# Moving key group K1 ahead of value group V0 in the order of input projections of a hybrid-attention decoder step

## The chip, the cores and the metric

The kernel runs as one program on the 8 cores of one Trainium2 chip. Every core holds 32 of the 256 prompt tokens and one of the 8 decode sequences (8 new tokens), 40 rows in all, and streams the whole weight set through its own SBUF. The time is device microseconds (us) of the slowest core. The profile is one execution, read on its slowest core (core 4).

## The reference, cut to what matters

One layer: an input projection gives queries, keys and values of a sliding-window attention with sinks (A) and of three dilated attentions (B), and two gates; the two attention outputs go through their own branch matrices, are gated, projected, normalised and followed by a squared-ReLU MLP.

```python
h = jnp.einsum('bsd,de->bse', x, w_in)
qa, ka, va, qb, kb, vb, ga, gb = jnp.split(h, _col_splits(), axis=-1)
qa = rope(qa.reshape(N, S, A_Q_HEADS, HEAD_DIM), pos).reshape(N, S, A_KV_HEADS, A_GROUP, HEAD_DIM)
...
kb = rope(kb.reshape(N, S, nbh, HEAD_DIM), pos).reshape(N, S, N_B_GROUPS, B_HEADS, HEAD_DIM)
vb = vb.reshape(N, S, N_B_GROUPS, B_HEADS, HEAD_DIM)
...
o_a, _ = banded_window_attn(qa, ka, va, 1, a_sinks[l])
for g, (win, dil) in enumerate(B_PATTERNS):
    o, lse = banded_window_attn(qb[:, :, g, :, None, :], kb[:, :, g], vb[:, :, g], dil)
...
br_a = jnp.einsum('bse,ed->bsd', o_a.reshape(N, S, A_Q_W), w_branch_a)
br_b = jnp.einsum('bse,ed->bsd', o_b, w_branch_b)
mix = jnp.einsum('bsd,de->bse', ga * br_a + gb * br_b, w_out)
h = layer_norm(ALPHA * x + mix, ln1_g, ln1_b)
u = jnp.square(jax.nn.relu(jnp.einsum('bsd,df->bsf', h, w_ff1) + b_ff1))
f = jnp.einsum('bsf,fd->bsd', u, w_ff2) + b_ff2
return layer_norm(ALPHA * h + f, ln2_g, ln2_b)
```

## The kernel before

**The ring of weights.** All weights are cut into chunks of 1 MB (128 x 2048 fp32), numbered c0, c1, ... in the order in which they are used. SyncE loads chunk c into slot c % 10 of `raw` (L285). It waits first until TensorE has finished chunk c-10 (`chunk_done`), so that at most ten chunks are under way or waiting. TensorE takes the chunks in order, and each engine has a program written out chunk by chunk in one loop over c.

**Groups.** `PROJ` lists the groups of chunks of the input projection, four chunks each (KA two). Q are queries, K keys, V values, G gates. Q0 is c0 to c3, and in the order before Q3 is c26 to c29, Q4 c30 to c33, V0 c34 to c37, K1 c38 to c41, K2 c42 to c45, V1 c46 to c49, V2 c50 to c53. There are three kinds of chunk on TensorE:

- an ordinary one (`product`, L916): eight matmuls for the core's own 40 rows;
- a paired one (`paired`, L927 and L928; K1 and V1): sixteen matmuls, since it computes the same columns also for the 32 rows of a partner core (`xp`);
- a wide one (`wide`, L941, L942, L947; KA, K0 and V0): the eight of L916 and 24 more for the 224 rows of all other cores. ScalarE first makes a rounded copy of the chunk (`split_high`, `whi`, L577), VectorE the rest that is left (`split_low`, `wlo`, L835).

**Banks.** Group number i of the list adds up its own rows in PSUM bank 0 (i even) or 3 (i odd). A paired or wide group puts the other rows into the next bank, a wide one into the next two.

**Rope.** Rows of Q and K are rotated on VectorE as jobs (`rotate`, L676, L677, L678, L693; each waits for the one before). `ROTATE_AT` says at which chunk a job stands in VectorE's program. ("own") is the core's 40 rows, ("A") and ("B") are the other rows, which VectorE reads directly in PSUM. A job adds one to `roped`. One chunk later in TensorE's program the job's result is transposed (`turn`, L991), four chunks later ScalarE copies it out (`turn_out`).

**What a group waits for.** A group's first matmul on TensorE waits for its chunk, for `folded` (the sum of the group two places ahead has left the bank) and, where the group uses the other rows' banks, for those that used them before. For the last:

```python
done = [g for g in OTHERS if ORDER[g] < i]
if any(g in COPIED for g in done):
    pe.wait_ge(others_copied, sum(g in COPIED for g in done))
rotated = [JOB[g, ROPED[g]] for g in done if g in ROPED and (i - ORDER[g]) % 2 == 0]
if rotated:
    pe.wait_ge(roped, max(rotated) + 1)
```

`ROPED` holds the last job that reads the other rows: B for KA and K0, A for K1. At one chunk number VectorE's program has the split of a wide chunk first, then a fold, then a rope job:

```python
if c in WIDE:
    split_low(WIDE.index(c))
...
if c in ROTATE_AT:
    rotate(JOB[ROTATE_AT[c]])
```

**Keys of the cache.** When V0 is done, GpSimd's queue loads the cached keys (`kvc`, 2304 KB, L323), which lie over the rows that V0 read. Six to fourteen chunks behind V0, nine of its blocks are transposed on TensorE (`turn_keys`, L1004), copied by ScalarE (L431) and stored by GpSimd. Scores and softmax stand from c53 on, the other projections, the MLP and its weights behind them.

Of the kernel before, what the change touches and what calls it, by code (L numbers as in the profile page):

```python
# [44 lines left out]
EPS = 1e-5  # L45


PROJ = [("Q", 0), ("KA", 0), ("Q", 1), ("K", 0), ("G", 0), ("Q", 2), ("G", 1), ("Q", 3), ("Q", 4), ("V", 0), ("K", 1), ("K", 2),
        ("V", 1), ("V", 2)] + [("G", g) for g in range(2, 8)]
BRANCH = [(k, n) for n in range(4) for k in ("BA", "BB")]  # L50
OUT = [("O", n) for n in range(4)]
FEED = [("F1", 0)] + [g for f in range(1, NF) for g in (("F1", f), ("F2", f - 1))] + [("F2", NF - 1)]
GROUPS = PROJ + BRANCH + OUT + FEED
NCHUNK_OF = {"Q": 4, "KA": 2, "K": 4, "V": 4, "G": 4, "BA": 2, "BB": 1, "O": 4, "F1": 4, "F2": 4}
FIRST, LAST, CHUNKS = {}, {}, []
for group in GROUPS:
# [17 lines left out]

ORDER = {group: i for i, group in enumerate(PROJ)}

# [3 lines left out]
    FIRST[("Q", 1)] + 3: (("KA", 0), "A"), FIRST[("Q", 1)] + 4: (("KA", 0), "B"), FIRST[("K", 0)] + 3: (("Q", 1), "own"),  # L80
    FIRST[("G", 0)] + 3: (("K", 0), "own"), FIRST[("Q", 2)]: (("K", 0), "A"),
    FIRST[("Q", 2)] + 1: (("K", 0), "B"), FIRST[("G", 1)] + 3: (("Q", 2), "own"),
    FIRST[("Q", 4)] + 3: (("Q", 3), "own"), FIRST[("V", 0)] + 3: (("Q", 4), "own"),
    FIRST[("K", 2)] + 3: (("K", 1), "own"), FIRST[("V", 1)]: (("K", 1), "A"), FIRST[("V", 1)] + 3: (("K", 2), "own"),
}
JOBS = [ROTATE_AT[c] for c in sorted(ROTATE_AT)]
SLOT = {job: c for c, job in ROTATE_AT.items()}
# [40 lines left out]
def program(nc, a, o):  # L128
    ctx = ExitStack()
    with ctx:  # L130
# [93 lines left out]
        def acc_bank(group):  # L224

            kind, n = group
            if kind == "O":
                return (2, 5, 0, 3)[n]
            return {"BA": (0, 3), "BB": (1, 4), "F1": (0, 1)}.get(kind, (0, 3))[
                (ORDER[group] if group in ORDER else n) % 2]  # L230
# [137 lines left out]
        def _(act):  # L368
# [133 lines left out]
            def shift_branches(n):  # L502
# [3 lines left out]
                else:  # L506
                    act.wait_ge(folded, len(PROJ) - 1 + n)
                act.activation(tmp_lo[0:NO, n % 2], bank[acc_bank(("BA", n))][LO:M], ACT.Copy)
# [31 lines left out]
            def shift_out(n):  # L540
                act.wait_ge(chunk_done, LAST[("O", n)] + 1)
                if n >= 2:
                    act.wait_ge(folded, len(PROJ) + n - 1)
                else:
# [13 lines left out]
            def shift_down(n):  # L558
                act.wait_ge(chunk_done, CHUNKS.index((("F2", NF - 1), n)) + 1)
                act.wait_ge(folded, len(PROJ) + 4 + n - 1)  # L560
                if n == 3:
# [9 lines left out]
            def split_high(j):  # L571
                c = WIDE[j]
                act.wait_ge(loaded[c % RAW], 16 * (c // RAW + 1))
                if j >= 1:
                    act.wait_ge(hi_used, j)
                    act.wait_ge(lo_done, j)
                act.activation(whi[:], raw[:, c % RAW], ACT.Copy).then_inc(hi_done, 1)  # L577
# [3 lines left out]
            for c in range(NC):  # L581
# [3 lines left out]
                if c in WIDE:  # L585
                    split_high(WIDE.index(c))
                for group in PROJ:
                    if c == LAST[group] + FOLD:
# [789 lines left out]
```

## Time and profile before

| what | us |
|---|---|
| median of 3 runs (lowest, highest) | 807.74 (805.48, 832.12) |
| the profiled execution's own time | 806.5 |
| its span on core 4, the slowest | 804.6 |
| spans of the eight cores | 796.8 to 804.6 |
| TensorE busy in the span | 607.9 |
| VectorE, ScalarE, GpSimd busy | 117.6, 100.6, 29.6 |
| moved by DMA | 261.05 MB |

The span runs from the first instruction to the last on that core; 1.9 us of the profiled execution's time lie around it. Busy time of an engine is the sum over the whole span, so it hides that the work differs by stage; the stages are read from timelines and from windows of time.

### The profile page before, as it was taken

The page shows a single profiled execution, that of the slowest core. Times are in us where ns is not written, and L with a number is a line of the kernel's source. Part 1 is how long each engine was busy: PE and PEld are TensorE (multiplying, and loading weights), DVE is VectorE, ACT ScalarE, POOL GpSimd, SP SyncE. Part 2 cuts the span into 40 slices and gives each one's busy share as a digit, 9 for nine tenths or more (in the row PEclk, how much of TensorE's full clock was granted, in tenths as well). Part 3 has the DMA queues.
Part 4 walks back from the last instruction along what each step waited for, and adds up shares of the span by engine and source line. Part 5 has one row for each costly group of instructions (what it writes and reads, how often), then busy time and mean ns, then how long its engine had stood idle before and what let it go on. Part 6 is the DMA issues. An engine that isn't in the chain of part 4 may idle for free.

```text
span 804.6 us, 6816 instructions; the slowest of 8 cores (796.8 to 804.6 us)
## 1 busy us (share of the span) xinstructions
PE 607.9 (76%) x2868; PEld 226.1 (28%) x2868; DVE 117.6 (15%) x214; ACT 100.6 (13%) x183; POOL 29.6 (4%) x80
## 2 busy tenths in 40 slices
PE   3598996999949998679796866666666666567664
PEld 0355431643314442232232321112211212122221
DVE  0352511322114201211210000000000000000004
ACT  1322111211322232102200000000000000000000
POOL 5000000001120020000000000000000000000000
PEclk9899999999969999999989999999999999999998
DMA  9999999999999999999999999999999999999991
GB/s 278 341 344 225 339 328 334 349 331 341 326 307 335 321 306 328 331 343 343 338 340 334 343 345 337 339 342 340 342 340 336 342 340 340 336 343 340 341 323 44
DMA packets 36950, 261.05 MB, mean 324 GB/s; under 512 B 4536, under 2 KB 4592, under 8 KB 6776
## 3 DMA queue, kind: packets, MB, share of 16 engines
q1 hardware_dynamic: 34472, 247.87, 91.8%
q0 software_dynamic: 2448, 12.74, 5.2%
q8 instruction: 23, 0.38, 0.2%
q14 instruction: 7, 0.06, 0.0%
HBM read 255.08 MB, written 7.73 MB: 327 GB/s over the span
## 4 chain that ended last, share of the span: by engine, by line
DMA 60%; PE 35%; issue 2%; DVE 1%; ACT 1%; SPq 0%; ACTq 0%
DMA s_raw<-in_w_dram 56%; PE psum L916 18%; DMA s_raw<-in_x_oth_dram 3%; PE psum L928 3%; PE psum L941 3%; PE psum L942 2%; PE psum L947 2%; PE psum L1043 1%; PE psum L1103 1%; PE psum L927 1%; PE psum L1162 1%; PE psum L1004 1%; PE psum L991 1%; ACT s_whi L577 0%; PE psum L1070 0%
## 5 line engine op out<-in xcount | busy, mean ns | idle before, releaser
L916 PE MATMUL psum<-s_raw,s_actT 128*40 128x512 f32 (+2 forms) x1088 | 263.7, 611 | 93.9 <-DMA s_raw<-in_w_dram 85.9
L916 PE MATMUL psum<-s_raw,s_uT 128*40 128x512 f32 (+1 forms) x512 | 123.4, 599 | 56.1 <-DMA s_raw<-in_w_dram 55.3
L916 PEld LDWEIGHTS psum<-s_raw,s_actT 128*40 128x40 f32 (+1 forms) x1088 | 73.4, 130 | 255.0 <-issue 143.3
L916 PEld LDWEIGHTS psum<-s_raw,s_uT 128*40 128x40 f32 (+1 forms) x512 | 30.3, 126 | 134.8 <-issue 134.4
L818 DVE TENSOR_TENSOR s_scratch<-psum,s_vecs 128x160 f32<-128x160 f32 x16 | 5.2, 325 | 362.0 <-PE psum L1214 362.0
L556 ACT ACTIVATE s_ue<-psum 104x512 f32<-104x512 f32 x16 | 9.6, 597 | 363.7 <-PE psum L916 363.7
L916 PE MATMUL psum<-s_raw,s_mT 128*40 128x512 f32 x128 | 30.7, 598 | 6.3 <-DMA s_raw<-in_w_dram 5.3
L941 PE MATMUL psum<-s_whi,s_xol 128*112 128x512 f32 (+1 forms) x96 | 33.7, 365 | 2.2 <-ACT s_whi L577 2.2
L942 PE MATMUL psum<-s_whi,s_xoh 128*112 128x512 f32 (+1 forms) x96 | 32.8, 355 | 0.0
L835 DVE TENSOR_TENSOR s_wlo<-s_raw,s_whi 128x2048 fp32r<-128x2048 f32 x10 | 22.9, 2291 | 50.5 <-ACT s_whi L577 50.5
L916 PE MATMUL psum<-s_raw,s_oT 128*40 128x512 f32 x96 | 22.8, 597 | 9.8 <-DMA s_raw<-in_w_dram 9.7
L927 PE MATMUL psum<-s_raw,s_xp 128*64 128x512 f32 x64 | 28.7, 596 | 1.8 <-DVE s_vnat L661 1.8
L928 PE MATMUL psum<-s_raw,s_actT 128*40 128x512 f32 x64 | 28.6, 595 | 0.0
L577 ACT ACTIVATE s_whi<-s_raw 128x2048 fp32r<-128x2048 f32 x10 | 19.1, 1911 | 55.6 <-PE psum L942 42.8
L941 PEld LDWEIGHTS psum<-s_whi,s_xol 128*112 128x112 f32 x96 | 16.7, 174 | 13.1 <-issue 6.1
L947 PE MATMUL psum<-s_wlo,s_xoh 128*112 128x512 f32 (+1 forms) x96 | 20.3, 357 | 0.0
L1214 PEld LDWEIGHTS psum<-s_sel,s_ue 104*128 104x128 f32 x128 | 15.5, 191 | 12.6 <-issue 12.6
L942 PEld LDWEIGHTS psum<-s_whi,s_xoh 128*112 128x112 f32 x96 | 16.7, 174 | 3.2
L1214 PE MATMUL psum<-s_sel,s_ue 104*128 104x40 f32 x128 | 17.4, 285 | 0.0
L947 PEld LDWEIGHTS psum<-s_wlo,s_xoh 128*112 128x112 f32 x96 | 15.1, 175 | 3.7
L380 ACT ACTIVATE s_tmp_lo<-psum 40x512 f32<-40x512 f32 (+1 forms) x16 | 9.2, 578 | 43.1 <-PE psum L916 19.9
L916 PEld LDWEIGHTS psum<-s_raw,s_mT 128*40 128x40 f32 x128 | 7.3, 116 | 26.0 <-issue 18.1
(218 smaller groups left out, 340.5 us busy)
## 6 DMA issues: line engine op xcount, KB each, us to landing
s_raw<-in_w_dram SPq DMA_DIRECT2D x233, 1024.0 KB, 28.9
s_kvc<-in_kT_b_dram POOLq DMA_DIRECT2D x1, 2304.0 KB, 16.1
s_kvc<-in_v_b_dram POOLq DMA_DIRECT2D x1, 2304.0 KB, 14.8
out_keep_b_dram<-in_cache_b_dram POOLq DMA_DIRECT2D x1, 2048.0 KB, 19.3
s_raw<-in_x_oth_dram SPq DMA_DIRECT2D x2, 896.0 KB, 23.7
out_keep_b_dram<-s_kvc POOLq DMA_DIRECT2D x7, 256.0 KB, 19.4
out_keep_b_dram<-s_mask_sb POOLq DMA_DIRECT2D x4, 256.0 KB, 8.5
s_raw<-in_w_dram SPq DMA_DIRECT2D x2, 512.0 KB, 25.8
```

The costliest lines, as they stand in the source:

```text
L380: act.activation(tmp_lo[0:NO, i % 2, 0:width], src[LO:M, 0:width], ACT.Copy).then_inc(lo_copied, 1)
L556: act.activation(ue[0:M, f % 2], bank[acc_bank(("F1", f))][0:M], ACT.Copy).then_inc(u_out, 1)
L577: act.activation(whi[:], raw[:, c % RAW], ACT.Copy).then_inc(hi_done, 1)
L835: dve.tensor_tensor(wlo[:], raw[:, c % RAW], whi[:].bitcast(F32), ALU.subtract).then_inc(lo_done, 1)
L916: mm = pe.matmul(out[low:low + x.shape[-1], 0:cols], x, w[:, t], start=first and t < 2, stop=last and t >= tiles - 2)
L927: pe.matmul(other[0:LO], xp[:, kt + t], w[:, t], **flags)
L928: mm = pe.matmul(out[LO:M], actT[:, kt + t, 0:NO], w[:, t], **flags)
L941: pe.matmul(out, xol[:, kt + t, some], hi[:, t], start=first and t == 0, stop=False)
L942: mm = pe.matmul(out, xoh[:, kt + t, some], hi[:, t], start=False, stop=False)
L947: mm = pe.matmul(out, xoh[:, kt + t, some], lo[:, t], start=False, stop=last and t == tiles - 1)
L991: mm = pe.transpose(bank[6 + j % 2][:, rows * t:rows * t + rows], src[:, P * t:P * t + P], ident[0:rows, 0:rows])
L1214: mm = pe.matmul(bank[2 + f % 2][:, NO * t:NO * t + NO], ue[0:M, f % 2, P * t:P * t + P], sel[0:M], start=True, stop=True)
```

## The change

K1 moves from behind V0 to the place of Q3; Q3 and Q4 move back, Q3 in front of V0 and Q4 behind it. In the new order K1 is c26 to c29, Q3 c30 to c33, V0 c34 to c37 as before, Q4 c38 to c41; all other groups keep their chunks. The launch code lays out the weights by the same list.

```diff
-PROJ = [("Q", 0), ("KA", 0), ("Q", 1), ("K", 0), ("G", 0), ("Q", 2), ("G", 1), ("Q", 3), ("Q", 4), ("V", 0), ("K", 1), ("K", 2),
+PROJ = [("Q", 0), ("KA", 0), ("Q", 1), ("K", 0), ("G", 0), ("Q", 2), ("G", 1), ("K", 1), ("Q", 3), ("V", 0), ("Q", 4), ("K", 2),
...
-    FIRST[("Q", 4)] + 3: (("Q", 3), "own"), FIRST[("V", 0)] + 3: (("Q", 4), "own"),
-    FIRST[("K", 2)] + 3: (("K", 1), "own"), FIRST[("V", 1)]: (("K", 1), "A"), FIRST[("V", 1)] + 3: (("K", 2), "own"),
+    FIRST[("Q", 3)] + 3: (("K", 1), "own"), FIRST[("V", 0)]: (("K", 1), "A"),
+    FIRST[("V", 0)] + 3: (("Q", 3), "own"), FIRST[("K", 2)] + 3: (("Q", 4), "own"), FIRST[("V", 1)] + 3: (("K", 2), "own"),
```

VectorE around the start of V0, before: after the fold of gate G1 come the fold of Q3 (L661), its rope, and then the splits of V0's chunks (L835).

```order
L661 TENSOR_TENSOR s_gates<-psum,s_tmp_lo 40x512 [waits lo_copied]
L661 TENSOR_TENSOR s_nat<-psum,s_tmp_lo 40x512 [waits roped,lo_copied]
L676 TENSOR_TENSOR s_ra<-s_nat,s_rope 40x512 [waits roped,folded]
L677 TENSOR_TENSOR s_rb<-s_nat,s_rope 40x8x32
L678 TENSOR_TENSOR s_rb<-s_nat,s_rope 40x8x32
L693 TENSOR_TENSOR s_rout<-s_ra,s_rb 40x512 [waits rope_mul,turned]
L835 TENSOR_TENSOR s_wlo<-s_raw,s_whi 128x2048 [waits chunk_done,hi_done] x3
```

The same place on VectorE in the change: K1's own rows stand where Q3's stood, and the job of K1's other rows (32x512, read from PSUM) stands between the split of V0's first chunk and those of the next two.

```order
L659 COPY s_nat<-s_tmp_lo 40x512 [waits roped,lo_copied]
L676 TENSOR_TENSOR s_ra<-s_nat,s_rope 40x512 [waits roped,folded]
L677 TENSOR_TENSOR s_rb<-s_nat,s_rope 40x8x32
L678 TENSOR_TENSOR s_rb<-s_nat,s_rope 40x8x32
L693 TENSOR_TENSOR s_knat<-s_ra,s_rb 40x512 [waits rope_mul,turned]
L835 TENSOR_TENSOR s_wlo<-s_raw,s_whi 128x2048 [waits chunk_done,hi_done]
L676 TENSOR_TENSOR s_ra<-psum,s_rope 32x512 [waits roped]
L677 TENSOR_TENSOR s_rb<-psum,s_rope 32x8x32
L678 TENSOR_TENSOR s_rb<-psum,s_rope 32x8x32
L693 TENSOR_TENSOR s_rout<-s_ra,s_rb 32x512 [waits rope_mul,turned]
L835 TENSOR_TENSOR s_wlo<-s_raw,s_whi 128x2048 [waits chunk_done,hi_done] x2
```

So a job of four instructions that stood behind K2 and at V1's first chunk now stands inside V0's splits. Before, V0's first matmul on TensorE waited for job 8 of the rope (K0's B, long past); K1 is now two places ahead of V0, both are odd, and both use bank 4 for other rows, so that V0's first matmul waits for K1's A, job 11.

TensorE at the end of V0, before: the last wide matmuls (L947), then K1's first pair, which waits for the copies of V0's other rows (`others_copied`).

```order
L947 MATMUL psum<-s_wlo,s_xoh 112x512 [waits lo_done]
L947 MATMUL psum<-s_wlo,s_xoh 112x512 x7
L927 MATMUL psum<-s_raw,s_xp 64x512 [waits loaded8,others_copied,folded]
L928 MATMUL psum<-s_raw,s_actT 40x512
L927 MATMUL psum<-s_raw,s_xp 64x512
```

The same place in the change:

```order
L947 MATMUL psum<-s_wlo,s_xoh 112x512 [waits lo_done]
L947 MATMUL psum<-s_wlo,s_xoh 112x512 x7
L916 MATMUL psum<-s_raw,s_actT 64x512 [waits loaded8,folded]
L916 MATMUL psum<-s_raw,s_actT 40x512
L916 MATMUL psum<-s_raw,s_actT 64x512
```

Q4's ordinary chunks stand there now, and they wait for no copy of the other rows.

## Rows read from the trace of the kernel before

**Rows 1.** The page: DMA share in 40 slices (tenths), the chain by engine.

```profile
DMA  9999999999999999999999999999999999999991
...
DMA 60%; PE 35%; issue 2%; DVE 1%; ACT 1%; SPq 0%; ACTq 0%
```

**Rows 2.** Stretches: length; busy PE, PEld, DVE, ACT, POOL; PEclk, DMA share, GB/s.

```profile
137.00:169.00 32.00, 31.05 (x134) 18.67 (x132) 11.71 (x9) 8.66 (x8) 0.00 (x0) 1.00 0.99 344
...
306.00:790.00 484.00, 341.49 (x1522) 106.35 (x1521) 31.05 (x66) 29.01 (x52) 1.01 (x2) 0.99 0.99 336
```

**Rows 3.** TensorE in order of time (start, us): c27, c33, c34; idle in brackets.

```profile
116.68 1.93 PE L916 MATMUL psum<-s_raw,s_actT 128*64 128x512 f32 x8
...
135.24 1.93 PE L916 MATMUL psum<-s_raw,s_actT 128*64 128x512 f32 x8 [1.50 <-DMA s_raw<-in_w_dram]
137.93 1.92 PE L916 MATMUL psum<-s_raw,s_actT 128*64 128x512 f32 x8 [0.76 <-DMA s_raw<-in_w_dram]
```

**Rows 4.** ScalarE in order of time: the rounded copy of c34.

```profile
137.82 1.91 ACT L577 ACTIVATE s_whi<-s_raw 128x2048 fp32r<-128x2048 f32 x1 [12.75 <-DMA s_raw<-in_w_dram]
```

**Rows 5.** VectorE in order of time: K0's last rope job, c34's split, K1's A job.

```profile
57.60 0.41 DVE L690 TENSOR_TENSOR s_rout<-s_ra,s_rb 112x256 f32<-112x256 f32 x1
...
139.76 2.29 DVE L835 TENSOR_TENSOR s_wlo<-s_raw,s_whi 128x2048 fp32r<-128x2048 f32 x1 [11.80 <-ACT s_whi L577]
...
188.40 0.68 DVE L676 TENSOR_TENSOR s_ra<-psum,s_rope 32x512 f32<-32x512 f32 x1
...
189.84 0.68 DVE L693 TENSOR_TENSOR s_rout<-s_ra,s_rb 32x512 f32<-32x512 f32 x1
```

**Rows 6.** TensorE: K0's first chunk; V0's end, K1's first pair, K2, first keys.

```profile
58.12 1.92 PE L916 MATMUL psum<-s_raw,s_actT 128*64 128x512 f32 x8
...
166.79 2.02 PE L947 MATMUL psum<-s_wlo,s_xoh 128*112 128x512 f32 x8
170.65 0.61 PE L927 MATMUL psum<-s_raw,s_xp 128*64 128x512 f32 x1 [1.84 <-DVE s_vnat L661]
...
184.91 3.61 PE L916 MATMUL psum<-s_raw,s_actT 128*40 128x512 f32 x16
188.45 0.66 PE L1004 MATMUL psum<-s_ident,s_kvc 128*128 128x128 f32 x4
```

**Rows 7.** TensorE at its two long idle times: 222.7 to 233.1, 396.3 to 399.8.

```profile
233.05 3.62 PE L1162 MATMUL psum<-s_mask_sb,s_copies 8*32 8x512 f32 x8 [10.33 <-issue]
236.60 3.68 PE L916 MATMUL psum<-s_raw,s_actT 128*64 128x512 f32 x8
...
399.76 2.01 PE L1197 MATMUL psum<-s_ident,s_r 40*128 40x40 f32 x16 [3.51 <-DVE s_r L795]
```

**Rows 8.** Busy time in the stretches around those two idle times.

```profile
222.00:245.00 23.00, 12.67 (x40) 3.12 (x36) 4.03 (x14) 4.22 (x10) 5.74 (x31) 0.70 0.99 320
396.00:412.00 16.00, 11.51 (x48) 4.99 (x48) 6.19 (x13) 0.89 (x2) 0.00 (x0) 0.68 1.00 339
```

**Rows 9.** Loads of c45 and c46, each with its time of issue and to landing.

```profile
L285 SPq DMA_DIRECT2D s_raw<-in_w_dram x1: 328/328/328, 153.6 to 153.6; - x1
DMA to landing us min/median/max: 18.2/18.2/18.2
...
L285 SPq DMA_DIRECT2D s_raw<-in_w_dram x1: 328/328/328, 161.2 to 161.2; - x1
DMA to landing us min/median/max: 17.0/17.0/17.0
```

**Rows 10.** The page's DMA issues: KB each, median us from issue to landing.

```profile
s_kvc<-in_kT_b_dram POOLq DMA_DIRECT2D x1, 2304.0 KB, 16.1
...
s_xs<-in_x_own_dram SPq DMA_DIRECT2D x1, 320.0 KB, 3.6
```

**Rows 11.** The 74 weight loads issued from 60 to 330 us.

```profile
L285 SPq DMA_DIRECT2D s_raw<-in_w_dram x74: 327/328/328, 65.8 to 327.7; - x74
DMA to landing us min/median/max: 11.9/21.5/30.0
```

## The prediction

> **What bounds the kernel now.** I read the page first, then its stretches, then the engines around the moved groups. The DMA engines are busy in nine tenths or more of every slice but the last, and loads are 60% of the chain that ended last [rows 1]. In V0's stretch and behind the attention the DMA share is 0.99 at 336 to 344 GB/s, while TensorE is busy for 31.05 of 32 us in the first and for 341.49 of 484 us in the second [rows 2]. So the time is that of the stream of weights. TensorE matters only where it is so late that the ten slots of the ring stay full of unused chunks and the stream runs dry. The question for any change of order is therefore not what an engine saves, but whether the stream is empty at some moment, and for how long.
>
> How near it is to that: from 60 to 330 us a load takes 11.9 to 30.0 us from issue to landing [rows 11]. The first load of the kernel, with nothing ahead of it, takes 3.6 us for 320 KB [rows 10]; the other 704 KB of a chunk at 336 GB/s add 2.1 us, so a chunk alone would take 5.7 us. Even the quickest load had about 6 us of other transfers in front of it; the stream never ran dry there. At V0 it is near. A wide chunk takes some 7.7 us on TensorE (V0's four go from 137.93 to 166.79 + 2.02 = 168.8 [rows 3, 6]), and 1 MB lands every 3.1 us. c45 is issued at 153.6 and lands at 171.8; c46 is issued at 161.2 [rows 9], c47 when V0's last chunk is done, at 168.8. When c47 is issued, about 3 us of c45 are left and then c46. That is the slack of V0: 171.8 - 161.2 = 10.6 us for c46, and for c47 some 6 us.
>
> **The change, part by part.**
>
> K1 in front of V0. Before, TensorE waits for loads there: from c27's start at 116.68 to c34's at 137.93 are 21.25 us, seven chunks take 7 x 1.93 = 13.5, so 7.7 us are idle [rows 3]. K1 behind V0 took from 170.65 to 184.91, 14.3 us with one transpose [rows 6], against 4 x 1.93 = 7.7 of Q3: 6.5 us more. That fits into the idle time; c33 lands when it did, at 135.24, and TensorE is done with it at 137.2 in both orders. Cost nothing; if the idle time were gone, up to 6.5 us of TensorE.
>
> V0's first matmul. It now waits for K1's A job, since K1 and V0 use the same bank for other rows. In VectorE's program this job stands behind the split of V0's first chunk, and the split needs the chunk itself. So what ran side by side comes one after the other: c34 lands at 137.8; ScalarE's copy takes 1.91 us from 137.82 [rows 4]; VectorE's split 2.29 us from 139.76, to 142.05; the job, as it ran before, from 188.40 to 189.84 + 0.68, 2.1 us [rows 5]. `roped` comes at 144.2 and TensorE starts c34 at 144.25 in place of 137.93: 6.3 us later, after 7 us of idleness. Nothing hides it, because TensorE has caught up with the stream. The profile has one place of the same build, K0's start behind KA's B job: that job ends at 57.60 + 0.41 = 58.01 and K0's first matmul starts at 58.12 [rows 5, 6]; there TensorE was late anyhow.
>
> The clock behind the idle time. After 10.33 us of idleness, and also after 3.51 us [rows 7], TensorE ran at the lower of its two clock levels: eight matmuls took 3.68 us in place of 1.93, and the granted clock was 0.70 over the 23 us around the one and 0.68 over the 16 us around the other [rows 8]. At half rate that makes 23 x 0.30 / 0.5 = 13.8 us and 16 x 0.32 / 0.5 = 10.2 us. Of the first, from 233.05 to 240.3 at least fell on matmuls, 7.2 us; of the second at least 10.2 - 3.5 = 6.7. Seven us of idleness lie between the two, so I expect the fall, for about 8 us of V0, which costs half, 4 us. Bounds: 0, if the clock holds, and 5.1, half of 10.2.
>
> V0's end. 6.3 + 4 us, and 0.4 us for the transposes of the A job, which now stand inside V0 (an estimate from K1's 14.3 us, which hold one such step beside 16 pairs). V0 ends at 168.8 + 10.7 = 179.5 (175.5 without the fall), its third chunk at 161.2 + 10.7 = 171.9 (167.9).
>
> The stream behind V0. c45 is issued 10 us later than before, at 164, and still lands at 171.8. c46 can only be issued at 171.9, when nothing is left. An emptied stream costs the gap and the start: 3.6 us for 320 KB alone against 1.0 at 336 GB/s, so 2.6 [rows 10]. c46 lands at 171.9 + 5.7 = 177.6, and c47 and the cached keys are issued at 179.5: 1.9 us more and again 2.6. Sum 0.1 + 2.6 + 1.9 + 2.6 = 7.2 us in which nothing moves. Bounds per start: 0, since a part of the 2.6 may lie behind the last byte, and 2.6; I take 2.6, from the only load that ran alone. The Trainium skill (DMA: Bandwidth & Descriptors, section "Anatomy of one DMA — SWDGE (gpsimd) path") puts the fixed cost of a transfer at some 2.0 us, most of it the receipt at the end; by it an estimate of the sum is 0.1 + 2.0 + 1.9 + 2.0 = 6.0. The row stands nearer to this kernel. Without the fall only c47 comes late, at 175.5 behind c46's landing at 174.9: 0.6 + 2.6 = 3.2 us.
>
> Q4 behind V0 and the wait that goes. K1's wait for the copies of V0's other rows, 1.84 us [rows 6], is gone, and Q4 takes 7.7 us where wait and K1 took 184.91 - 168.8 = 16.1. This gain of 8.4 us on TensorE is not kept: the first transpose of the cached keys needs their load, which starts when V0 is done and takes 16.1 us [rows 10]. Before, TensorE got there at 188.45, 19.6 us behind V0 [rows 6]; now it would be there after 7.7 + 3.6 = 11.3 us and waits some 5 us for the load. The keys start 16.4 us behind V0's end, at 195.9, 7.4 us later than before, as late as the stream. So both go on at their old distance. If the clock falls once more in that wait, 4 us are lost on TensorE, inside the 6 us that the quickest load had to spare [rows 11]. Queued behind the late keys are ScalarE's copies and GpSimd's stores and mask load, which keep their distance to TensorE too.
>
> The rest. The moved rope jobs, folds and transposes are as many as before and run beside matmuls; GpSimd's copies of Q4's rows stand behind the mask load as they did. Behind 306 us only the stream counts, so 7.2 us lost are 7.2 us at the end. Against the profiled execution's own time this gives 806.5 + 7.2 = 813.7; the median of the runs is 1.2 us above that execution, so I say 814 for the change.
>
> **The rivals.**
>
> 1. The wait is there and the clock holds: 3.2 us, 809.7. For it: seven idle us would follow 20 us and more of dense work, K1 and Q3. Against: both idle times above ended at half rate, the shorter was 3.51 us.
>
> 2. Not slower: the wait is covered, since TensorE comes to V0 late. It would have to be 6.3 us late; it has 7.7 - 6.5 = 1.2 us to spare instead. Then V0 ends as before and the 8.4 us on TensorE buy nothing, since the stream is full at V0 already: 805 to 808. A true gain would need a stream that runs dry today, and the shares of 0.99 leave a few tenths of a us for that.
>
> 3. Slower by more than 2%, one mechanism: the lower clock lasts through V0. V0's 30.9 us become 62, it ends near 206, and the stream stands from 172 on but for single loads, 30 us or more: 838. It decides once the half rate holds for more than some 25 us; the rows show 10.2 and 13.8 in all, under dense work after the wait, which speaks against it.
>
> **How the numbers follow.** Forecast, wait with a fall of the clock, 810.5 to 818: 0.64. Rival 1, 808 to 810.5: 0.18. Rival 2, 805 to 808: 0.12. Rival 3: 0.03. The same mechanism, but with a second emptying in the attention, 818 to 822: 0.03. The range 806 to 820 leaves out rival 3, a part of rival 2 and the upper edge. A measurement of this kernel tells about 2%, 16 us, from no change; almost all cases lie within it: faster 0.02, same 0.94, slower 0.04.
>
> **What would show it.** On TensorE an idle time of about 7 us ahead of c34, ended by VectorE's rope (L693), and then eight matmuls of L916 in 3.7 us; K1's chunks from 114 to 129 without idle time; V0's end near 179.5 (175.5 if the clock holds); loads c46 and c47 that take under 7 us or find a DMA share clearly under 0.99 between 168 and 185; a wait of about 5 us ahead of the first L1004; the rate behind 306 us unchanged. Wrong it would be if TensorE started c34 at once, or if the stream stayed full although V0 ended 10 us later; then something other than the ring's slots sets when a load runs.

## The result, and the profile after

The change took 820.99 us in the median of four runs (816.05 to 828.14), the kernel before 808.08 in the rounds shown beside it; ratio 1.0185, 95% interval 1.0152 to 1.0218. The forecast was 814 in a range from 806 to 820, so the direction held and the time lies 1 us above the range. A median here is over all runs; a ratio leaves out executions in which one die was clearly slower than the other at a lower clock, or the time lay well above the kernel's fastest. In three of the four runs of the change two to four cores had a mean granted clock of 0.92 to 0.94, where the others had 0.96 to 0.97, and the slowest core, which sets the time, was one of these. The fourth run, without such a core, took 816.05. The profile after shows what lies behind the lower mean: a granted clock of 0.81 for a time. So the cores have to be read apart.

The spans of the eight cores in the profile after, with their mean granted clock:

```profile
core 0: 810.4 us, clock 0.959
core 1: 806.4 us, clock 0.962
core 2: 816.3 us, clock 0.937
core 3: 819.4 us, clock 0.935
core 4: 808.0 us, clock 0.962
core 5: 804.2 us, clock 0.963
core 6: 809.0 us, clock 0.959
core 7: 808.8 us, clock 0.960
```

Six cores end 2 to 9 us later than in the profile before, cores 2 and 3 some 20 us. First the six. Core 4 is the core of all rows of before, so its stages compare directly. Its end does not: it is only 3.4 us later, while the span of one core differs by several us from run to run of the same kernel (core 4 of the kernel before had spans of 800.2 to 810.1 in sixteen runs of the third group below). So the price is read from means over cores. TensorE at V0's start, at V0's end, and at the first cached keys (start, us; idle in brackets), answering to [rows 3, 6]:

```profile
145.10 3.64 PE L916 MATMUL psum<-s_raw,s_actT 128*64 128x512 f32 x8 [7.03 <-DVE s_rout L693]
...
176.46 2.02 PE L947 MATMUL psum<-s_wlo,s_xoh 128*112 128x512 f32 x8
...
196.32 1.11 PE L1004 MATMUL psum<-s_ident,s_kvc 128*128 128x128 f32 x4 [6.89 <-DMA s_kvc<-in_kT_b_dram]
```

VectorE there, answering to [rows 5]: c34's split, then the last instruction of K1's A job.

```profile
140.67 2.29 DVE L835 TENSOR_TENSOR s_wlo<-s_raw,s_whi 128x2048 fp32r<-128x2048 f32 x1 [6.31 <-ACT s_whi L577]
...
144.32 0.68 DVE L693 TENSOR_TENSOR s_rout<-s_ra,s_rb 32x512 f32<-32x512 f32 x1
```

TensorE is idle for 7.03 us until the A job has ended (144.32 + 0.68 = 145.0), then starts V0 at 145.10 and takes 3.64 us for eight matmuls, the lower of its two levels. V0 ends at 178.5 in place of 168.8, and the cached keys keep TensorE waiting for 6.89 us. Behind that wait the clock is at its lower level once more: four transposes take 1.11 us, where they took 0.66 before [rows 6].

The loads of c45, c46 and c47 on core 4, answering to [rows 9], each with its issue and its time to landing:

```profile
L285 SPq DMA_DIRECT2D s_raw<-in_w_dram x1: 328/328/328, 162.9 to 162.9; - x1
DMA to landing us min/median/max: 8.2/8.2/8.2
...
L285 SPq DMA_DIRECT2D s_raw<-in_w_dram x1: 328/328/328, 170.9 to 170.9; - x1
DMA to landing us min/median/max: 5.3/5.3/5.3
...
L285 SPq DMA_DIRECT2D s_raw<-in_w_dram x1: 328/328/328, 178.5 to 178.5; - x1
DMA to landing us min/median/max: 9.0/9.0/9.0
```

c46 is issued at 170.9, while c45 is landing (171.1), and lands at 176.2; from there to the issue of c47 at 178.5 the ring has nothing under way. Before, c45 and c46 took 18.2 and 17.0 us, behind others [rows 9]. The same hole in stretches of time on core 4 (length; busy PE, PEld, DVE, ACT, POOL; PEclk, DMA share, GB/s; the short stretches lie inside the long ones):

```profile
137.00:170.00 33.00, 25.97 (x107) 14.79 (x104) 9.40 (x8) 7.12 (x5) 0.00 (x0) 0.90 0.93 324
168.00:170.00 2.00, 2.00 (x10) 1.49 (x9) 0.00 (x0) 0.90 (x1) 0.00 (x0) 1.00 0.13 53
170.00:172.00 2.00, 2.00 (x10) 0.84 (x10) 0.95 (x1) 1.55 (x4) 0.00 (x0) 1.00 0.02 8
170.00:180.00 10.00, 10.00 (x44) 5.43 (x42) 4.92 (x6) 3.01 (x7) 0.56 (x1) 1.00 0.29 107
176.00:178.00 2.00, 2.00 (x10) 1.54 (x9) 0.00 (x0) 0.00 (x0) 0.00 (x0) 1.00 0.00 0
178.00:180.00 2.00, 2.00 (x11) 0.52 (x9) 0.68 (x1) 1.46 (x3) 0.56 (x1) 1.00 0.00 0
...
306.00:790.00 484.00, 347.49 (x1538) 109.29 (x1537) 31.06 (x66) 30.31 (x54) 1.01 (x2) 0.99 1.00 340
```

From 170 to 180 us the DMA engines were busy for 0.29 of the time; before, the share was 0.99 in V0's stretch and behind 306 us [rows 2]. They stand almost still from 168 us, 3 us before c45 has landed, to 172, and again from 176 to 180. Behind 306 us the rate is no lower than before (340 against 336 GB/s).

Now core 3, and core 4 in the same stretches for comparison. First core 3, then core 4:

```profile
155.00:190.00 35.00, 35.00 (x136) 19.12 (x134) 9.05 (x9) 8.01 (x13) 0.56 (x1) 0.81 0.66 222
...
258.00:314.00 56.00, 56.00 (x314) 23.54 (x315) 13.69 (x40) 11.59 (x38) 5.38 (x10) 0.81 0.81 263
```

```profile
155.00:190.00 35.00, 34.43 (x156) 17.98 (x155) 12.82 (x14) 8.66 (x15) 0.56 (x1) 1.00 0.71 241
...
258.00:314.00 56.00, 56.00 (x353) 24.64 (x349) 9.96 (x23) 15.93 (x37) 5.39 (x10) 1.00 1.00 329
```

Core 3's clock stands at 0.81 from V0 through the attention. In the attention TensorE is busy all the time on both cores. At 0.81 it is too slow for the stream, which empties a second time: the DMA share is 0.81 against 1.00, and the fourteen loads issued there take 9.0 us in the median to landing against 15.5 on core 4. 56 us x 0.19 = 10.6 us are lost there, about what core 3 ends later than core 4, 11.4 us.

### The profile page after: what moved, and what is told of

Its sections match the earlier page's. It is cut to its first block, busy times and chain, and to the rows that moved or that the text cites. A ratio compares the mean times of both kernels' runs of the same rounds, so it can differ in the third digit from the quotient of the medians.

```text
span 819.4 us, 6815 instructions; the slowest of 8 cores (804.2 to 819.4 us)
## 1 busy us (share of the span) xinstructions
PE 633.6 (77%) x2868; PEld 237.4 (29%) x2868; DVE 117.5 (14%) x214; ACT 100.7 (12%) x183; POOL 29.6 (4%) x80
## 4 chain that ended last, share of the span: by engine, by line
DMA 60%; PE 35%; issue 2%; DVE 1%; ACT 1%; SPq 0%; ACTq 0%; DVEq 0%
DMA s_raw<-in_w_dram 54%; PE psum L916 19%; DMA s_raw<-in_x_oth_dram 3%; PE psum L941 3%; PE psum L942 2%; DMA s_kvc<-in_kT_b_dram 2%; PE psum L947 2%; PE psum L928 2%; PE psum L1043 1%; PE psum L1103 1%; PE psum L1004 1%; PE psum L1162 1%; ACT s_whi L577 1%; PE psum L991 1%; PE psum L1070 1%
## 5 line engine op out<-in xcount | busy, mean ns | idle before, releaser
L916 PE MATMUL psum<-s_raw,s_actT 128*40 128x512 f32 (+2 forms) x1088 | 277.1, 639 | 90.1 <-DMA s_raw<-in_w_dram 77.1
L916 PE MATMUL psum<-s_raw,s_uT 128*64 128x512 f32 (+1 forms) x512 | 123.6, 599 | 54.7 <-DMA s_raw<-in_w_dram 54.3
L916 PEld LDWEIGHTS psum<-s_raw,s_actT 128*40 128x40 f32 (+1 forms) x1088 | 76.7, 134 | 256.0 <-issue 151.0
L916 PEld LDWEIGHTS psum<-s_raw,s_uT 128*64 128x64 f32 (+1 forms) x512 | 30.6, 126 | 133.0 <-issue 132.6
L941 PE MATMUL psum<-s_whi,s_xol 128*112 128x512 f32 (+1 forms) x96 | 36.4, 389 | 2.4 <-ACT s_whi L577 2.4
L942 PE MATMUL psum<-s_whi,s_xoh 128*112 128x512 f32 (+1 forms) x96 | 35.3, 378 | 0.0
L927 PE MATMUL psum<-s_raw,s_xp 128*64 128x512 f32 x64 | 31.8, 650 | 0.0
L928 PE MATMUL psum<-s_raw,s_actT 128*40 128x512 f32 x64 | 31.7, 647 | 0.0
L835 DVE TENSOR_TENSOR s_wlo<-s_raw,s_whi 128x2048 fp32r<-128x2048 f32 x10 | 22.9, 2291 | 55.0 <-ACT s_whi L577 41.8
L941 PEld LDWEIGHTS psum<-s_whi,s_xol 128*112 128x112 f32 x96 | 18.6, 194 | 14.6 <-issue 8.2
L947 PE MATMUL psum<-s_wlo,s_xoh 128*112 128x512 f32 (+1 forms) x96 | 21.2, 368 | 0.0
L942 PEld LDWEIGHTS psum<-s_whi,s_xoh 128*112 128x112 f32 x96 | 18.6, 194 | 3.3
L1214 PEld LDWEIGHTS psum<-s_sel,s_ue 104*128 104x128 f32 x128 | 15.5, 191 | 12.6 <-issue 12.6
L947 PEld LDWEIGHTS psum<-s_wlo,s_xoh 128*112 128x112 f32 x96 | 15.8, 182 | 3.8
```

Source lines behind the costliest of these rows:

```text
L835: dve.tensor_tensor(wlo[:], raw[:, c % RAW], whi[:].bitcast(F32), ALU.subtract).then_inc(lo_done, 1)
L916: mm = pe.matmul(out[low:low + x.shape[-1], 0:cols], x, w[:, t], start=first and t < 2, stop=last and t >= tiles - 2)
L927: pe.matmul(other[0:LO], xp[:, kt + t], w[:, t], **flags)
L928: mm = pe.matmul(out[LO:M], actT[:, kt + t, 0:NO], w[:, t], **flags)
L941: pe.matmul(out, xol[:, kt + t, some], hi[:, t], start=first and t == 0, stop=False)
L942: mm = pe.matmul(out, xoh[:, kt + t, some], hi[:, t], start=False, stop=False)
```

## The experiments

Three theories were set against each other. **Theory 1.** The late V0 empties the stream, and that costs some 7 us on every core; the clock of 0.81 is not made by the change. **Theory 2.** The change brings the clock of 0.81 about. **Theory 3.** K1's place and Q4's, with the wait for the cached keys, cost the time, whatever V0's start does. In each comparison the kernel before ran on the same chip in the same rounds. Beside the ratio of the runs I use the mean span of all cores whose clock kept above 0.95 in the mean, over all runs and cores; its standard error is 0.2 to 0.6 us, if the spans are taken as independent.

First group, one chip.

**before_again**: the kernel before, unchanged.

> The kernel before, unchanged, to see core by core how often its cores run at a granted clock of about 0.81 as cores 2 and 3 did in the profile of the change. Theory 1 (the late V0 empties the stream; the clock of 0.81 on single cores is not made by the change): 805 to 809, cores at clocks of 0.96 to 0.98, and two or more cores near 0.93 about as often as in the change. Theory 2 (the change itself brings the clock of 0.81): hardly any core below 0.95 here. Theory 3 (order itself): 805 to 809, no word on the clock.

818.79 us, ratio 0.9954 (0.9894 to 1.0013). Theory 2 falls here as far as it says that the clock of 0.81 needs the change: in all six runs at least two cores of the kernel before ran near 0.94 in the mean, 24 of 48 spans. The profiled run has two pairs of them:

```profile
core 0: 812.7 us, clock 0.940
core 1: 816.4 us, clock 0.939
core 2: 797.5 us, clock 0.970
core 3: 801.2 us, clock 0.975
core 4: 810.9 us, clock 0.937
core 5: 813.9 us, clock 0.939
```

and core 4 of it, in a stretch behind V0 and in the attention:

```profile
176.00:230.00 54.00, 54.00 (x224) 19.06 (x222) 8.29 (x16) 9.69 (x20) 4.93 (x9) 0.81 0.99 328
252.00:330.00 78.00, 78.00 (x404) 31.52 (x401) 12.46 (x33) 19.49 (x51) 5.39 (x10) 0.81 0.90 292
```

The old order too empties its stream in the attention when TensorE runs at 0.81. Cores above 0.95: 800.7; below: 814.6.

**after_again**: the change, unchanged.

> The change, unchanged, in the same chip and rounds. Theory 1: cores that keep their clock near 0.96 end about 7 us later than in the kernel before (804 to 811), and only cores near 0.93 end at 813 or later; as often as in the kernel before. Theory 2: pairs of cores near 0.93 in most runs, 816 to 822 in the median. Theory 3: 7 us or more on every core.

824.59 us, ratio 0.995 (0.9843 to 1.0057), no difference that can be read, since both kernels are measured by their cores at 0.81. Cores above 0.95: 807.0 against 801.5 of the kernel before in these rounds, 5.5 us; below it 16 of 48 spans, in five of six runs, no more than in the kernel before on this chip.

**rope_first**: K1's two rope jobs one chunk earlier.

```diff
-    FIRST[("Q", 3)] + 3: (("K", 1), "own"), FIRST[("V", 0)]: (("K", 1), "A"),
+    FIRST[("Q", 3)] + 2: (("K", 1), "own"), FIRST[("Q", 3)] + 3: (("K", 1), "A"),
```

> The change, with both rope jobs of K1 one chunk earlier in VectorE's program, so that K1's A job stands ahead of the split of V0's first chunk; nothing else moves. Theory 1: no idle time of 6 to 7 us ahead of c34, V0 starts as its chunk lands near 138 and ends near 169 to 170 at the full clock, the stream stays full: 805 to 810, a ratio to the kernel before of 0.997 to 1.004. Theory 2: the clock of 0.81 comes from the step out of that idle time, so it is gone as well, same time. Theory 3 (K1's place, Q4's short time behind V0 and the wait for the cached keys cost the time): still 813 or more.

815.49 us, ratio 0.9826 (0.9759 to 0.9892); cores above 0.95: 801.9 against 801.5. The whole loss is gone with two jobs moved by a chunk, so theory 3 falls: K1 stands in front of V0 here, Q4 behind it. The ratio below 1 comes from the clock: the three runs that enter it had no core below 0.95, while every run of the kernel before had some; see the repetitions.

**late_v0**: the order before, with Q3's rope job moved behind the split of V0's first chunk and V0's first matmul made to wait for it.

```diff
-    FIRST[("Q", 4)] + 3: (("Q", 3), "own"), FIRST[("V", 0)] + 3: (("Q", 4), "own"),
+    FIRST[("V", 0)]: (("Q", 3), "own"), FIRST[("V", 0)] + 3: (("Q", 4), "own"),
...
-                        rotated = [JOB[g, ROPED[g]] for g in done if g in ROPED and (i - ORDER[g]) % 2 == 0]
+                        rotated = [JOB[g, ROPED[g]] for g in done if g in ROPED and (i - ORDER[g]) % 2 == 0] + [JOB[("Q", 3), "own"]] * (group == ("V", 0))
```

> The order of the kernel before, with Q3's rope job behind the split of V0's first chunk and V0's first matmul made to wait for it; K1 stays behind V0. Theory 1: idle 6 to 7 us ahead of c34, half clock for about 7 us, V0 ends near 178, loads c46 and c47 find an empty stream: 7 us on every core that keeps its clock, 813 to 816 in all. Theory 2: as theory 1, and in most runs two or more cores near 0.93, 816 to 822. Theory 3: 805 to 810, since the order is that of before.

825.93 us, ratio 1.0029 (0.9953 to 1.0106), blurred by the cores at 0.81 in both. Cores above 0.95: 808.1 against 801.5, 6.6 us, about as the change itself (5.5 in these rounds). On cores 0 to 5 of its profile TensorE was idle for 7.0 to 7.9 us ahead of c34. Such a wait alone makes the loss, without any change of order.

Second group, another chip, on which none of the 17 runs of the kernel before had a core below 0.95.

**busy_wait**: the change, with matmuls in V0's wait that keep TensorE busy.

```diff
+                    if group == ("V", 0):
+                        for t in range(24):
+                            low, wide_x = LO * (t % 2), (LO, NO)[t % 2]
+                            pe.matmul(bank[own][low:low + wide_x], xp[:, 0, 0:wide_x], xp[:, 0:8].rearrange("p k n -> p (k n)"), start=True, stop=True)
```

> The change, with 24 matmuls ahead of V0 that use rows already in SBUF and write V0's own bank, which V0's first matmuls overwrite; they fill 5.6 us of the idle time, so the clock should hold, while V0 still starts when K1's A job is done, near 144. Theory 1 (the late V0 empties the stream, wait and clock each with their share): no granted clock of 0.5 around 145, V0 ends near 175.5 in place of 178.5, cores at a mean clock above 0.95 end 3 to 4 us later than those of the kernel before (about 805 against 801.5) and 3 us earlier than those of the change (807.3). Rival (the wait alone empties the stream, the clock is of no account): as the change, 807. Rival (the clock is all): as the kernel before, 801.5.

819.06 us, ratio 1.0111 (1.0092 to 1.013); cores above 0.95: 812.8 against 805.7, 7.1 us where 3 to 4 were expected. The filling was mis-sized. On core 4 (the added lines are L961 to L964 in this kernel):

```profile
137.79 10.48 PE L964 MATMUL psum<-s_xp 128*40 128x512 f32 x48
148.09 1.89 PE L916 MATMUL psum<-s_raw,s_actT 128*40 128x512 f32 x8
```

The 24 stand as 48 instructions and took 10.3 us; the clock held (1.89 us), but V0 started at 148.1, 3 us later than in the change, and ended on the eight cores at 178.6 in the mean. So V0's end, and with it the loss, was that of the change by another way.

**later_still**: the change, with c34's split done three times.

```diff
+                if JOBS[j] == (("K", 1), "A"):
+                    dve.wait_ge(lo_done, WIDE.index(FIRST[("V", 0)]) + 1)
+                    for n in range(2):
...
+                        dve.tensor_tensor(wlo[:], raw[:, FIRST[("V", 0)] % RAW], whi[:].bitcast(F32), ALU.subtract).then_inc(again, 1)
```

> The change, with VectorE making the split of V0's first chunk three times in place of once ahead of K1's A job, 4.6 us more; nothing else. Theory 1: idle about 11.7 us ahead of c34, V0 ends near 183, and since the stream is empty already, each us more is a us at the end: cores above a mean clock of 0.95 near 812, 11 us later than those of the kernel before. Rival (the loss is in the other places, such as the wait for the cached keys): as the change, 807.

822.77 us, ratio 1.0156 (1.0135 to 1.0177); cores above 0.95: 816.6 against 805.7, 10.9 us where 11 were expected. TensorE was idle 12.0 us ahead of c34 on core 0 and 12.4 on core 4, V0 ended at 183.1 in the mean. Against the change on the third chip (after_3 below) that is 5.6 us later, and the loss is 4.1 us larger: most of a further us of waiting is a us at the end.

**rope_first_2**: the same kernel as rope_first.

> The change with K1's two rope jobs one chunk earlier, a second time. Cores above a mean clock of 0.95: 801 to 803, as the kernel before. Theory 1: it gains nothing on the kernel before by itself, and its ratio to it only depends on which cores ran at 0.81 for a time, 0.99 to 1.01. Rival (the order of the change, once its wait is taken away, brings fewer cores to 0.81 than the order before): fewer than one run in two with a core below 0.95, and a ratio of 0.98 to 0.99.

809.37 us, ratio 0.9986 (0.9967 to 1.0005); cores 805.2 against 805.7, and none below 0.95 in either. No gain over the kernel before where no core falls.

Third group, a third chip, on which 16 of 17 runs of the kernel before had no core below 0.95.

**after_3**: the change, unchanged.

> The change once more, to have it on a chip or in rounds where few cores run at 0.81. Theory 1: where no core of either kernel falls below a mean clock of 0.95, its cores end 6 to 7 us later than those of the kernel before, a ratio of 1.007 to 1.010. Rival (the change by itself costs the 15 us of the first measurement): 1.015 or more also there.

817.76 us against 809.47, ratio 1.0087 (1.0054 to 1.012); cores above 0.95: 812.0 against 805.2, 6.8 us. This is the change's own price where hardly a core falls: 7 us, not the 13 of the first measurement (15 by its ratio).

**busy_wait_12**: busy_wait with `range(12)`.

> As the kernel with 24 filling matmuls, with 12 of them: those 24 took 10.3 us and not 5.6, so V0 started at 148 and not at 144. Twelve should take 5.2 us, keep the clock and leave V0's start to K1's A job. Theory 1 (only the moment of V0's end counts, and the first 3.4 us of lateness are free): V0 ends near 175.5, cores above 0.95 end 3 to 4 us later than those of the kernel before. Rival (the wait costs 6 to 7 us whatever the clock does): 6 to 7 us later.

815.82 us, ratio 1.007 (1.0042 to 1.0098); cores above 0.95: 810.4 against 805.2, 5.2 us. On six cores the clock held, and core 4 shows the case as it was meant:

```profile
136.62 5.33 PE L964 MATMUL psum<-s_xp 128*40 128x512 f32 x24
143.69 1.93 PE L916 MATMUL psum<-s_raw,s_actT 128*64 128x512 f32 x8 [1.74 <-DVE s_rout L693]
...
172.90 2.02 PE L947 MATMUL psum<-s_wlo,s_xoh 128*112 128x512 f32 x8
```

V0 ends there at 174.9. On cores 0 and 1 the clock still fell behind 2.1 to 2.3 us of idleness, and V0 ended at 177.7; on core 5 it held behind 2.72 us. The mean of the eight is 176.2, the loss lies between the 3 to 4 us expected and the 6 to 7 of the rival, as V0's end lies between 175.5 and 177.7. Wait and clock both have a share (5.2 us with the clock held on six cores, 6.8 with the fall on all in after_3, on one chip); the wait's is the larger.

**rope_first_3**: rope_first a third time.

> The change with K1's rope jobs one chunk earlier, a third time, for the question how often its cores fall to 0.81. Cores above 0.95: as the kernel before within 1 us. If cores of the kernel before run at 0.81 in most runs here and those of this kernel in half of them or fewer, as on the first chip, a ratio of 0.98 to 0.99; on a chip where no core falls, 0.997 to 1.001.

810.28 us, ratio 1.0004 (0.9983 to 1.0026); cores 805.6 against 805.2; one of its twelve runs had cores below 0.95, one of seventeen of the kernel before (0.87 to 0.91 in the mean, lower than the 0.93 to 0.94 of the first chip). The order of the change without its wait is as fast as the order before, and no version here beats both. Core 4 has the full stream again, and still the wait for the cached keys:

```profile
170.00:180.00 10.00, 10.00 (x50) 3.37 (x46) 3.00 (x6) 3.08 (x7) 0.11 (x1) 1.00 0.98 316
```

```profile
167.23 2.02 PE L947 MATMUL psum<-s_wlo,s_xoh 128*112 128x512 f32 x8
186.40 1.11 PE L1004 MATMUL psum<-s_ident,s_kvc 128*128 128x128 f32 x4 [6.19 <-DMA s_kvc<-in_kT_b_dram]
```

V0's end in the mean of the eight cores of a profile, later than the 168.4 of the profile before; the idle time of the DMA engines from 137 to 200 us in the same profiles, more than the 0.3 us of before (63 us less the mean DMA share); and the loss on cores above 0.95:

| kernel | V0 ends later, us | DMA idle longer, us | loss, us |
|---|---|---|---|
| rope_first | 0.4 | 0.1 | 0.4 |
| rope_first_2 | 0.8 | -0.2 | -0.5 |
| rope_first_3 | 1.0 | 0.2 | 0.4 |
| busy_wait_12 | 7.8 | 6.3 | 5.2 |
| after_3 | 9.0 | 6.9 | 6.8 |
| busy_wait | 10.2 | 8.3 | 7.1 |
| later_still | 14.6 | 13.4 | 10.9 |

So the loss goes with the hole in the stream. The hole is 1 to 2 us shorter than the lateness, which loads still under way would explain. The loss is up to 2.5 us smaller than the hole; where that comes back is not shown.

## Why the prediction was right or wrong

**What bounds the kernel**: right. The stream sets the time; where it is kept full (rope_first) 8 us gained on TensorE behind V0 buy nothing.

**K1 in front of V0 costs nothing**: right, but the spare time of 1.2 us was used up. On core 4 TensorE runs without a gap from c27 on, and c33 ends at 138.1 in place of the 137.2 said; c34 landed only at 138.7, when ScalarE starts on it. K1's own job ends at 134.4 on VectorE, ahead of the split.

**V0's first matmul waits**: right, in place and size. 7.0 us of idleness said, 7.03 found, with the chain landing, ScalarE, VectorE's split, A job. The start itself is 0.85 us later than said (145.10 for 144.25), as c34 landed later in this execution. late_v0 shows that this wait alone makes the loss, rope_first that it is the whole of it.

**The clock**: the fall came on all eight cores (3.61 to 3.65 us for c34's first eight matmuls); its price was mis-sized. Said were 8 us of matmuls at half rate and 4 us of cost. On core 4 c34 took from 145.10 to about 154.85, 9.75 us against some 7.7, so the cost was 2.1 us, which is about 4 us at half rate. busy_wait_12 agrees in that the fall adds to the loss without being most of it.

**V0's end and the empty stream**: said 179.5 without more than single loads under way from 172; found 178.5, the late start and the smaller cost of the clock partly cancelling; c46 alone in 5.3 us (said 5.7), and a DMA share of 0.29 from 170 to 180. **7.2 us** were said; 6.8 were measured on the cores that kept their clock in after_3 (by its ratio, 1.0087 of 809.47, 7.0 us). How close that is owes something to luck: on core 4 the DMA engines stood almost still from 168 us, where the prediction began its sum at 171.8, and their idle time from 137 to 200 us is some 9.5 us longer than before, while the mean over cores in after_3 is 6.9.

**The wait for the cached keys**: said 5 us and first keys at 195.9; found 6.89 us and 196.32. It is hidden, as said: it is in rope_first as well, which loses nothing.

**The step that failed** is the last one: "Against the profiled execution's own time this gives 806.5 + 7.2 = 813.7; the median of the runs is 1.2 us above that execution, so I say 814", with a range that ended at 820 and left times above it only a few chances in 100. It took all cores of the change to run at the clocks of that one execution, in which no core had fallen to 0.81. In three of the four runs of the change two to four cores had their mean clock down to 0.92 to 0.94, and the time of the slowest core went to 820 and more; the one run without such a core took 816.05, inside the range. For such a core the prediction's "second emptying in the attention, 818 to 822" is what the rows show, 0.81 in the place of a second wait; it had 0.03. That this clock also comes without the change is shown by before_again. Whether the change makes it more frequent is open. On the first group's chip at least one core was below 0.95 in all 17 runs of the kernel before, in 5 of 6 of the change, and in 3 of 6 of rope_first. But in the rounds of the first measurement three of the four runs of the kernel before took 805 to 808 us, which leaves no room for a core that loses 14 us, while three of the four of the change had such cores. On the other two chips it is rare in all: one of 34 runs of the kernel before, two of six of after_3 (one of them by a core at 0.949), two of five of later_still (one by a core at 0.950), none of busy_wait and busy_wait_12.

**The rivals.** Rival 1 (the clock holds) is what core 4 of busy_wait_12 shows. Rival 2 needed TensorE to be late; it was not. Rival 3 did not come: half rate lasted some 4 us. But a third clock, 0.81, lasted from V0 through the attention on cores 2 and 3.

## What to carry to other kernels

Where a stream of loads is the bound, ask of a moved step not what it takes but what it must now stand behind: here four short instructions of VectorE were put behind a split that needs the newest load, and TensorE, which had been waiting for that same load, waited for the sum of all three. Price a wait by the hole that it makes in the stream: what loads under way cover is free (1 to 2 us here), and most of the rest is paid at the end. And read the clock of every core before a sum from one profile is called the time of eight.

## What the runs showed of the hardware

A granted clock of 0.81 between the two usual levels showed up in pairs of cores: 2 and 3 in the profile after, 0 and 1 as well as 4 and 5 in that of before_again, while the other pair of the same die kept its clock. It stood for about 160 us (153 to 315 us on core 2 of the profile after, where the mean is 0.71 between 215 and 258; about 175 to 332 on core 4 of before_again) and cost a core some 14 us in the kernel before, 814.6 against 800.7. How often a core's mean clock lay below 0.95 differed by chip: in all 17 runs of the kernel before on one, in none of 17 on another, in one of 17 on a third (there at 0.87). The Trainium skill (TensorE: Matmul & The Clock Gate, section "Seeing it yourself") names 13/16 of the full clock, 0.81, as a third state that a whole die takes. In these two profiles the trace differs, since only a pair of a die's cores takes it: from 153 to 190 us of the profile after cores 2 and 3 stand at 0.81, cores 0 and 1 at 1.00; in other runs, for which only the mean clocks are on record, all four cores of a die were at 0.93 to 0.95 (cores 4 to 7 in one run of before_again).
